# Sample attention: two 64-row blocks, one per sequence, in place of four 32-row blocks, one per pair of heads

## The edit

The rows of a score bank are laid out anew: rows `b2 * 64` to `(b2 + 1) * 64` belong to one sequence, with head h at `h * 8`. The table `sel_at` that spreads the mask follows. The stationary operand `qblk` has 64 columns for each sequence and pair of heads (of which the 16 of that pair are not zero), where it had 32. For the scores four products add into the 64 rows of a sequence, one for each pair of heads, as before over all 512 keys: eight products of 128x64 stationary in place of eight of 128x32. For the values one product of 64 stationary columns by all 512 value columns stands in place of four of 32 by 128, 8 in place of 32 for a pair; most of what it computes (rows of a head by value columns of another) is not used. The output bank is therefore 512 wide in place of 256: the copy out of it is 512 wide, four transposes turn it in place of two, and the eight copies into `mix` take one head of both sequences each, in place of four. The queries are laid into `qblk` by 8 copies in place of 16.

```diff
--- before.py
+++ after.py
@@ -103,7 +103,7 @@
         for b2 in range(2):
             for h in range(H):
                 for q in range(DS):
-                    m[(2 * i + b2) * DS + q, h // 2 * 32 + b2 * 16 + h % 2 * DS + q] = 1
+                    m[(2 * i + b2) * DS + q, b2 * 64 + h * DS + q] = 1
         sel.append(m)
     parts["sel_at"] = np.concatenate(sel, 1)
     parts["in_batch"] = (r[:, None] < NS) & (r[:, None] // DS == np.arange(DB)[None])
@@ -2347,10 +2347,10 @@
     kts = [k.view(m.take(4 * 512), 4, 512) for _ in range(3)] + [k.view(k.z_at, 4, 512)]
     S = [k.view(m.take(LS), LS) for _ in range(2)]
     PT = k.view(m.take((NPG + 1) * P), NPG + 1, P)
-    qblk = k.view(m.take(DB * 4 * 32), DB * 4, 32)
+    qblk = k.view(m.take(DB * 4 * 64), DB * 4, 64)
     ktn = k.view(m.take(4 * NS), 4, NS)
     assert m.at <= k.split
-    osb = k.psC[:, 0:2 * P]
+    osb = k.psC[:, 0:512]
     stat = k.psC[:, 512:512 + 3 * IT].rearrange("p (a b) -> p a b", a=3)
     mix = k.view(k.hT_at, KD, TOK)
     kl, vl = k.stream.keys_landed, k.stream.values_landed
@@ -2387,7 +2387,7 @@
             for p in range(4):
                 last = pe.transpose(k.psum[7][:, p * NS:(p + 1) * NS], k.psA[0:NS, AW + p * P:AW + (p + 1) * P], k.c["ident"][0:NS, 0:NS])
             last.then_inc(prep_pe, 1)
-            pe.wait_ge(prep, 2 * H + 1)
+            pe.wait_ge(prep, 9)
 
             def turn(n):
                 pe.wait_ge(kl[n % KV_RING], 64 * (n // KV_RING + 1))
@@ -2412,10 +2412,10 @@
                 mask_product(it, bank, c * 512, 512)
                 pe.wait_ge(kept_a, 4 * (m + 1))
                 pe.wait_ge(kept_v, 4 * (m + 1))
-                for b2 in range(2):
-                    for p in range(4):
-                        last = pe.matmul(bank[p * 32:(p + 1) * 32, :], qblk[:, (2 * it + b2) * 4 + p, :], kts[(2 * m + b2) % 4][:, p, :],
-                                         start=False, stop=(b2 == 1), skip_group_check=True)
+                for p in range(4):
+                    for b2 in range(2):
+                        last = pe.matmul(bank[b2 * 64:(b2 + 1) * 64, :], qblk[:, (2 * it + b2) * 4 + p, :], kts[(2 * m + b2) % 4][:, p, :],
+                                         start=False, stop=(p == 3), skip_group_check=True)
                 last.then_inc(qk, 1)
 
             def new_keys(it):
@@ -2424,10 +2424,10 @@
                 if i >= 2:
                     pe.wait_ge(copied, i - 1)
                 mask_product(it, bank, PAST, NS)
-                for b2 in range(2):
-                    for p in range(4):
-                        last = pe.matmul(bank[p * 32:(p + 1) * 32, 0:NS], qblk[:, (2 * it + b2) * 4 + p, :], ktn[:, p, :],
-                                         start=False, stop=(b2 == 1), skip_group_check=True)
+                for p in range(4):
+                    for b2 in range(2):
+                        last = pe.matmul(bank[b2 * 64:(b2 + 1) * 64, 0:NS], qblk[:, (2 * it + b2) * 4 + p, :], ktn[:, p, :],
+                                         start=False, stop=(p == 3), skip_group_check=True)
                 last.then_inc(scores, 1)
 
             def turn_weights(it, g):
@@ -2435,7 +2435,7 @@
                 if g == 0:
                     pe.wait_ge(exped, it + 1)
                     if it:
-                        pe.wait_ge(laid, 4 * it)
+                        pe.wait_ge(laid, 8 * it)
                 if n:
                     pe.wait_ge(p_kept, n)
                 for j in range(4 * g, min(4 * g + 4, NPG + 1)):
@@ -2457,17 +2457,15 @@
                         pe.wait_ge(vl[(n + b2) % KV_RING], 64 * (n // KV_RING + 1))
                 for j in range(4):
                     for b2 in range(2):
-                        for p in range(4):
-                            last = pe.matmul(k.psum[6][p * 32:(p + 1) * 32, b2 * P:(b2 + 1) * P], PT[:, 4 * c + j, p * 32:(p + 1) * 32],
-                                             ring[(n + b2) % KV_RING][:, j, p * P:(p + 1) * P],
-                                             start=(c == 0 and j == 0 and b2 == 0), stop=False, skip_group_check=True)
+                        last = pe.matmul(k.psum[6][b2 * 64:(b2 + 1) * 64, :], PT[:, 4 * c + j, b2 * 64:(b2 + 1) * 64],
+                                         ring[(n + b2) % KV_RING][:, j, :], start=(c == 0 and j == 0), stop=False)
                 last.then_inc(v_used, 1)
 
             def turn_output(it):
                 pe.wait_ge(p_kept, PG * (it + 1))
                 pe.wait_ge(out_kept, it + 1)
-                for b2 in range(2):
-                    last = pe.transpose(k.psum[7][:, b2 * P:(b2 + 1) * P], osb[:, b2 * P:(b2 + 1) * P], k.c["ident"])
+                for p in range(4):
+                    last = pe.transpose(k.psum[7][:, p * P:(p + 1) * P], osb[:, p * P:(p + 1) * P], k.c["ident"])
                 last.then_inc(o_turned, 1)
 
             def values_step(it, c):
@@ -2482,9 +2480,8 @@
                     values(it, NCH - 1)
                     pe.wait_ge(p_kept, PG * (it + 1))
                     for b2 in range(2):
-                        for p in range(4):
-                            last = pe.matmul(k.psum[6][p * 32:(p + 1) * 32, b2 * P:(b2 + 1) * P], PT[0:NS, NPG, p * 32:(p + 1) * 32],
-                                             k.psA[0:NS, 2 * AW + p * P:2 * AW + (p + 1) * P], start=False, stop=True, skip_group_check=True)
+                        last = pe.matmul(k.psum[6][b2 * 64:(b2 + 1) * 64, :], PT[0:NS, NPG, b2 * 64:(b2 + 1) * 64], k.psA[0:NS, 2 * AW:3 * AW],
+                                         start=False, stop=True)
                     last.then_inc(out, 1)
 
             turn(0)
@@ -2545,11 +2542,8 @@
             dve.wait_ge(zero, 1)
             for h in range(H):
                 lo, p = (h % 2) * HD, h // 2
-                for b2 in range(2):
-                    at = (2 * b2 + h % 2) * DS
-                    dst = qblk.rearrange("d (i b p) n -> d i b p n", b=2, p=4)[lo:lo + HD, :, b2, p, at:at + DS]
-                    src = k.psum[6][lo:lo + HD, p * NS:(p + 1) * NS].rearrange("d (i b q) -> d i b q", b=2, q=DS)[:, :, b2, :]
-                    dve.tensor_copy(dst, src).then_inc(prep, 1)
+                dst = qblk.rearrange("d (b p) n -> d b p n", p=4)[lo:lo + HD, :, p, h * DS:(h + 1) * DS]
+                dve.tensor_copy(dst, k.psum[6][lo:lo + HD, p * NS:(p + 1) * NS].rearrange("d (b q) -> d b q", b=DB)).then_inc(prep, 1)
             dve.tensor_copy(ktn.rearrange("p a n -> p (a n)"), k.psum[7][:, 0:4 * NS]).then_inc(prep, 1)
 
             def keep_weights(it, g):
@@ -2563,12 +2557,11 @@
 
             def lay_output(it):
                 dve.wait_ge(o_turned, it + 1)
-                for b2 in range(2):
-                    for h2 in range(2):
-                        rows, at = slice(h2 * HD, (h2 + 1) * HD), SEQ + (2 * it + b2) * DS
-                        src = k.psum[7][rows, b2 * P:(b2 + 1) * P].rearrange("d (p n) -> d p n", p=4)
-                        src = src[:, :, (2 * b2 + h2) * DS:(2 * b2 + h2 + 1) * DS]
-                        dve.tensor_copy(mix[rows, 0:4, at:at + DS], src).then_inc(laid, 1)
+                for h in range(H):
+                    lo, p = (h % 2) * HD, h // 2
+                    src = k.psum[7][lo:lo + HD, p * P:(p + 1) * P].rearrange("d (b n) -> d b n", b=2)[:, :, h * DS:(h + 1) * DS]
+                    dst = mix[lo:lo + HD, p, SEQ + it * 2 * DS:SEQ + (it + 1) * 2 * DS].rearrange("d (b q) -> d b q", b=2)
+                    dve.tensor_copy(dst, src).then_inc(laid, 1)
 
             def values_step(it, c):
                 if c == 0:
@@ -2583,7 +2576,7 @@
                     dve.wait_ge(inverted, it + 1)
                     if it:
                         dve.wait_ge(o_turned, it)
-                    dve.tensor_scalar(osb, k.psum[6][:, 0:2 * P], stat[:, 2, it:it + 1], None, ALU.mult).then_inc(out_kept, 1)
+                    dve.tensor_scalar(osb, k.psum[6][:, :], stat[:, 2, it:it + 1], None, ALU.mult).then_inc(out_kept, 1)
 
             keep_keys(dve, dve.tensor_copy, (1, 3), kept_v, 0)
             keep_keys(dve, dve.tensor_copy, (1, 3), kept_v, 1)
```

## The computation

```python
s = jnp.einsum('bqhd,bqkhd->bhqk', q, kg, preferred_element_type=f32) * (HEAD_DIM_ATT ** -0.5)
s = jnp.where(valid[:, None], s, -jnp.inf)
p = jax.nn.softmax(s, axis=-1)
o = jnp.einsum('bhqk,bqkhd->bqhd', p.astype(vg.dtype), vg, preferred_element_type=f32)
```

## Baseline

| | |
|---|---|
| median of 3 runs | 2055.06 us (2051.81 to 2056.95) |
| profiled execution: its own time | 2055.06 us |
| profiled execution: span | 2053.3 us |
| TensorE busy | 1840.0 us (90%) |
| TensorE weight loads | 1591.3 us (77%) |
| VectorE busy | 1193.1 us (58%) |
| ScalarE busy | 682.1 us (33%) |
| GpSimd busy | 280.4 us (14%) |
| mean granted clock of TensorE | 0.945 |

### One profiled run, no edit

The page is one execution under the profiler, slowest core; times in us unless marked ns, Lnnn a source line. Parts: engine busy times, 40 slices in busy tenths (PEclk is TensorE's granted clock), DMA queues, the critical chain, the costliest instruction groups (busy, mean ns, idle before and its releaser), DMA issues. The chain is left out here.

```text
span 2053.3 us, 34867 instructions
## 1 busy us (share of the span) xinstructions
PE 1840.0 (90%) x13377; PEld 1591.3 (77%) x13377; DVE 1193.1 (58%) x2344; ACT 682.1 (33%) x1376; POOL 280.4 (14%) x317
## 2 busy tenths in 40 slices
PE   5999999986588986998786699999999999999997
PEld 5888899986267874566564587999999999999996
DVE  4275488999956546765342367455445544555546
ACT  5332247653523322553332244212112212111113
POOL 5414323211511002001133100000000000000000
PEclk8999999999689986999998799999999999999998
DMA  6224322111010004403899651211111111111102
GB/s 154 74 67 121 96 81 73 31 42 50 13 43 2 3 2 144 170 1 104 264 386 365 219 167 42 82 42 42 42 41 52 42 42 48 66 42 42 42 31 87
DMA packets 121985, 177.43 MB, mean 86 GB/s; under 512 B 33256, under 2 KB 73833, under 8 KB 121692
## 3 DMA queue, kind: packets, MB, share of 16 engines
q1 hardware_dynamic: 104476, 118.05, 17.7%
q0 software_dynamic: 17344, 57.16, 8.8%
HBM read 156.64 MB, written 18.01 MB: 85 GB/s over the span
## 5 line engine op out<-in xcount | busy, mean ns | idle before, releaser
L2609 PE MATMUL banks<-front_h_hi,front_w_hi 128*128 128x364 f32 (+2 forms) x744 | 256.7, 345 | 23.8 <-POOL front_w_lo L635 10.3
L2609 PE MATMUL banks<-h_hi,ml_up_hi 128*128 128x364 f32 (+1 forms) x768 | 253.7, 330 | 1.8 <-DVE h_lo L2800 1.8
L2610 PE MATMUL banks<-h_lo,ml_up_hi 128*128 128x364 f32 (+1 forms) x768 | 253.3, 330 | 0.0
L2611 PE MATMUL banks<-h_hi,ml_up_lo 128*128 128x364 f32 (+1 forms) x768 | 253.2, 330 | 0.0
L3037 DVE TENSOR_TENSOR x<-x,banks 128x512 f32<-128x512 f32 x256 | 175.7, 686 | 126.2 <-PE banks L2611 126.0
L2610 PE MATMUL banks<-front_h_lo,front_w_hi 128*128 128x364 f32 (+2 forms) x744 | 249.0, 335 | 0.0
L2611 PE MATMUL banks<-front_h_hi,front_w_lo 128*128 128x364 f32 (+2 forms) x744 | 248.6, 334 | 0.0
L2609 PE MATMUL banks<-ml_down_hi,ml_hid_hi 128*128 128x512 f32 x512 | 199.9, 390 | 2.5 <-DVE ml_hid_lo L3015 2.5
L2610 PE MATMUL banks<-ml_down_lo,ml_hid_hi 128*128 128x512 f32 x512 | 200.0, 391 | 0.0
L2611 PE MATMUL banks<-ml_down_hi,ml_hid_lo 128*128 128x512 f32 x512 | 199.9, 390 | 0.0
L299 DVE TENSOR_SCALAR_CACHE_REDUCE work<-arena,work 128x384 bf16<-128x384 f32 (+5 forms) x194 | 176.1, 957 | 1.0 <-issue 0.3
(11 more groups left out here) (457 smaller groups left out, 3332.6 us busy)
## 6 DMA issues: line engine op xcount, KB each, us to landing
upper<-in_cache_k SPq DMA_DIRECT2D x128, 256.0 KB, 6.2
upper<-in_cache_v POOLq DMA_DIRECT2D x112, 256.0 KB, 5.8
arena<-in_w_up SPq DMA_DIRECT2D x32, 512.0 KB, 4.2
arena<-in_w_down SPq DMA_DIRECT2D x32, 512.0 KB, 5.6
work<-in_w_in POOLq DMA_DIRECT2D x30, 512.0 KB, 4.6
op_raw<-in_w_out SPq DMA_DIRECT2D x24, 512.0 KB, 3.7
arena<-in_x_prompt SPq DMA_DIRECT2D x8, 512.0 KB, 5.2
upper<-in_cache_v SPq DMA_DIRECT2D x16, 256.0 KB, 5.2
```

Of the source, the lines that this page charges most:

```text
L2609: pe.matmul(out, lh, rh, start=start, stop=False)
L2610: pe.matmul(out, lh, rl, start=False, stop=False)
L2611: return pe.matmul(out, ll, rh, start=False, stop=stop)
```

## Timing with the edit

Slower: a run takes 1.5% more time than it did.

| | before | after |
|---|---|---|
| median | 2053.43 us (4 runs, 2050.01 to 2056.95) | 2086.95 us (4 runs, 2085.52 to 2087.48) |
| span of the profiled execution | 2053.3 us | 2082.5 us |
| first product of the sample attention to first product of the output projection | 208.1 us (956.2 to 1164.3) | 238.7 us (955.3 to 1194.0) |

The ratio is 1.0153, 95% interval 1.0130 to 1.0177: 1.5% slower, or 33.5 us. Three later runs of the changed kernel took 2077.46 to 2086.20 us, and thirteen of the kernel before, in the session of the first experiments, had a median of 2055.89, so the difference may be a few us smaller. The stage of the change is 30.6 us longer and the profiled execution 29.2 us, so within the spread of the runs the whole difference lies in this stage.

The account below looks back on a forecast made before the run. TensorE work in the sample attention was to set the cost, partly hidden in waits for pages: 63 us added - 28 filled - 6 of slow clock = +29 us, so 2084 us, range 2073 to 2099.

Parts of the forecast that it names:

- The main cause: Scores and values on TensorE: 64-column products overlap two at a time, 32-column four; a group takes 3.84 us.
- The added work: Sample attention on TensorE: 16 x 1.92 + 16 x 1.9 = 61 us, plus about 2 for keys, turns, eviction, memset.
- The filled waits: TensorE's waits for pages, 13.9 us for keys and 14.5 for values: nearly all 28 us filled by added work.
- waits left unfilled: Sample attention: if added work did not fill TensorE's page waits, time would rise to 2110 us; no separate chance given.
- The clock: TensorE after its longest waits: slow groups, 3.42 us in place of 1.95 for values; some 6 us go.
- The other side: 64-column overlap as deep as 32-column, or long instructions closer: under 35 us added, 2055 us; same 0.03, faster 0.02.

Follow-up runs that it names:

- the first experiments: Against the kernel before: new scores alone 2059.97 us, new values alone 2080.97; halved page traffic in kernel before 2019.45, in changed kernel 2074.66.

## Looking back

### Why the prediction came out right, and which of its terms were off

The prediction was 2084 us, made of 63 us of added TensorE work, less 28 us of waits for pages that it would fill, less 6 us of half-clock work. A group below is what one pair of key blocks (one of 16) needs of one kind of product; a record is an entry of the profile, two for each fp32 product. Measured: 2086.95 us against 2053.43, ratio 1.0153 with an interval of 1.0130 to 1.0177.

**The main cause.** Products that fill 32 of the 128 output columns of the array ran four at a time; with 64 columns they run two at a time (in the trace after the change they start in pairs). The number of products times their moving columns stayed the same, so, divided by how many run side by side, it doubled. A group of scores went from 1.86 to 3.58 us and one of values from 1.89 to 3.58 us, start to start, 16 of each. Two runs show that this is the cost. With half the moving columns in the products of scores and values, and all else of the change in place, the groups took 1.95 us and the kernel 2059.8 us, 0.2% over the kernel before (interval 0.05% to 0.38%). And with half of the page traffic, which leaves TensorE hardly a page to wait for, the kernel took 2019.5 us before the change and 2074.7 us after it, a difference of 55 us: nearly the whole added work shows when there is little left to fill. The Trainium skill, TensorEngine Tiling (Array Packing), section Theoretical Speedup, gives up to twofold for 64 columns and up to fourfold for 32; the durations here agree, 3.58 against 1.86 us for 16 records of 512 moving columns. Fewer instructions gain nearly nothing: the 64 short records of a group of values took 1.89 us before, the 16 long ones of a group of scores, of the same total length, 1.86 us.

**The added work: mechanism right, size too large.** The sum took twice the busy time of a group, 1.92 us of added time for scores and 1.9 for values. But a group did not double: it took 3.65 us where a doubling gives 3.84, so some 0.2 us of its duration did not grow with the columns side by side. Start to start the addition is 1.72 us for scores and 1.69 us for values, together 16 x 3.41 = 54.6 us. New keys (0.36 to 0.62 us), new values (0.57 to 1.01) and output turns (0.38 to 0.60), four of each, add 3.7 us, where the prediction had put down 2. That is 58 us, not 63.

**The filled waits: right, a little too large.** TensorE's waits for keys and values fell from 28.4 to 4.7 us: 24 us, not 28. The other waits cancel, which the prediction did not look at: 3.7 us of waiting for ScalarE's copies of transposed keys went, and the wider output path added some 3 us, as VectorE's copies into `mix` took 1.58 us in place of 0.84 at the end of each round while TensorE stood. All idle time of the stage fell by 23.7 us (53.4 to 29.7). Some of the rest stands where values of two blocks follow each other at the end of a round: 2.58 us ahead of the last group of the third round. With the page traffic halved the change costs 22 us more than with the full one (55.2 against 33.5 us), which is what filled waits and regained clock together gave back. For waits left unfilled the prediction named 2110 us; its own 63 us of added work would have made that 2118.

**The clock: overstated.** Six microseconds were to be won because TensorE would wait less and so be at full clock more often. The granted clock from 1110 us to the end of the stage did rise, from 0.76 to 0.87. But the idle stretch ahead of the values of the last round, 4.68 us before and 5.47 us after, is no wait for a page. In it TensorE waits for the maximum and the exponentials of that round, done at 1158.03 us after the change, and then for VectorE's copies of the output of the round before, done at 1159.72 us; it starts at 1159.83 us. Behind it the granted clock is 0.50, the lower of its two levels (1.2 and 2.4 GHz), and a group of values now takes 6.48 us where it took 3.56: 2.9 us of addition in place of 1.7. Adding what the slow groups take over their full-clock time gives, as an estimate, some 12.5 us before and 9.5 us after, 3 us won. The terms as measured, 58 - 24 - 3 = 31 us, agree with the 30.6 us by which the stage grew; 63 - 28 - 6 = 29 came near because its errors cancelled, 5 us too much work against 7 us too much given back. That much was luck.

**Which half pays.** With the new scores alone the kernel was 4 us slower, with the new values alone 24 us, though the two add nearly the same work, some 29 and 30 us. Ahead of that run I had expected 5 to 16 us for the values, and that was wrong. The scores run in all four rounds as the keys arrive and took the waits for keys from 13.9 to 3.2 us. The values start a round later, at 1009 us, and four of their 16 groups close the stage, where few waits for pages are left; with them alone 21 us of waits for pages stayed, and groups of up to 6.58 us ran behind waits at half clock. Some 3 us of the 24 are the longer waits of the wider output path, which comes with the values. That the position is the reason for most of the rest is read from the trace; it was not tried by moving the values.

**The other side.** The kernel would have ended not slower if 64-column products overlapped as deeply as 32-column ones. They do not: the groups went from 1.9 to 3.6 us, and fewer, longer records did not make up for it.

### What to carry to other kernels

Before joining small blocks into larger ones, multiply out records x moving columns / column groups side by side: fewer and longer instructions are worth little if the array then does work that is thrown away. Measure a group from its start to the start of the next, and scale only what the columns take. And ask of each part of added work which wait stands next to it: the scores found their waits and cost 4 us, the values mostly did not and cost 24 us, for nearly the same work on TensorE.

### What the runs showed of the hardware that was not expected

The two halves of the array's output columns, on which the 64-column products run side by side, overlap even when their products are not neighbours in the program. With the order of the products changed so that the eight records of one half stand ahead of the eight of the other, a group took 5.42 us, between the 3.65 us of alternating halves and the 6.8 us of no overlap (16 x 0.427 us, the distance from one record of a half to the next), and the kernel 2133.8 us (one run) in place of 2087. The second half's first record started 1.77 us after the group's first, when about five of the eight records of the first half had started. Alternating the halves is still 47 us better here. The Trainium skill, TensorE: Matmul & The Clock Gate, Part 3, has products of different tiles side by side, and the trace agrees with that much. It also has the starts and ends of products in strict program order; in this trace a record of the second half starts at 972.89 us, ahead of one of the first half at 973.32 us, though all of the first half stand ahead of it in the program. The measurement decides here, and the time of the group, 5.42 us, bears it out. How far ahead the engine looks was not measured.
